# Down projection of a hybrid decoder: 16 groups of twelve matmuls for a tile in place of 24 of eight

## The edit

The 24 products of a unit feed the down projection in two halves of twelve instead of three thirds of eight: 16 groups of twelve matmuls, each with one add on VectorE. A group takes its weights from two neighbouring pieces, and the weights are laid out anew for that. A step of ACTB comes free after the last group of its half. In the timetable the first twelve up projections stand in one run in place of eight, and many places and assumed lengths are changed; the ring, the buffers and the other instructions are the same. The core of the diff (places of the first mixer slot and small offsets of the other engines are left out):

```diff
-SLOT_LENGTH = {0: 148.0, 1: 272.0, 2: 181.14, NSLOT - 1: 122.0}
+SLOT_LENGTH = {0: 152.49, 1: 283.1, 2: 181.14, NSLOT - 1: 125.67}
...
-        return dict(lru=lambda j, h: 9.05 * j, bd=9.0, sc=lambda i, h: 68.0 + 3.3 * i, gate=lambda j, h: 101.93 + 8.0 * j,
-                    out=lambda m, h: 171.39 + 13.5 * m)
-    return dict(lru=lambda j, h: 6.02 * j, bd=8.3, sc=lambda i, h: 20.0 + 5.6 * i, gate=lambda j, h: 92.02 + 4.38 * j,
-                out=lambda m, h: 124.0 + 6.7 * m)
+        return dict(lru=lambda j, h: 9.05 * j, bd=9.0, sc=lambda i, h: 69.6 + 3.3 * i, gate=lambda j, h: 101.93 + 8.11 * j,
+                    out=lambda m, h: 171.39 + 14.3 * m)
+    return dict(lru=lambda j, h: 5.42 * j, bd=8.41, sc=lambda i, h: 20.0 + 5.73 * i, gate=lambda j, h: 89.28 + 3.15 * j,
+                out=lambda m, h: 124.0 + 6.19 * m)
...
-        return dict(up=lambda j: 7.5 + 7.0 * j if j < 8 else 99.26 + 10.8 * (j - 8),
-                    dn=lambda q, m: (67.33 + 4.16 * m, 188.71 + 5.0 * m, 266.33 + 3.6 * m)[q])
+        return dict(up=lambda j: 7.5 + 8.13 * j if j < 12 else 165.0 + 8.0 * (j - 12),
+                    dn=lambda q, m: (120.0 + 6.0 * m, 266.89 + 3.82 * m, 267.38 + 3.6 * m)[q])
     if s == NSLOT - 1:
-        return dict(up=lambda j: 10.0 + 3.8 * j, dn=lambda q, m: (50.0 + 4.0 * m, 85.35 + 3.6 * m, 106.26 + 1.6 * m)[q])
-    return dict(up=lambda j: 9.0 + 6.06 * j if j < 8 else 78.0 + 6.36 * (j - 8), dn=lambda q, m: (70.0 + 3.0 * m, 132.87 + 4.76 * m, 181.0 + 2.2 * m)[q])
+        return dict(up=lambda j: 10.0 + 3.8 * j, dn=lambda q, m: (65.93 + 4.0 * m, 107.13 + 1.9 * m, 106.26 + 1.6 * m)[q])
+    return dict(up=lambda j: 9.15 + 6.06 * j if j < 12 else 90.6 + 5.51 * (j - 12), dn=lambda q, m: (104.0 + 5.5 * m, 180.46 + 2.4 * m, 180.47 + 2.53 * m)[q])
...
-                for i in range(24):
+                    rows.append((base + f["up"](j) + 1.91 * h, "u", u, j))
+                    rows.append((base + f["up"](j) + 1.59 * (h + n), "g", u, j))
+                for i in range(16):
                     rows.append((base + f["dn"](i // 8, i % 8) + 1.6 * h, "dn", u, i))
                 if u // NT == DEPTH - 1:
-                    rows.append((base + f["dn"](2, 7) + 9.0, "mmf", u, 0))
+                    rows.append((base + f["dn"](1, 7) + 9.0, "mmf", u, 0))
...
-    length = {"mm0": 1.6, "mm1": 0.33, "mm2": 0.4, "mmf": 0.4, "bd": 0.4, "out": 2.38}
+    length = {"mm0": 1.6, "mm1": 0.33, "mm2": 0.4, "mmf": 0.18, "bd": 0.4, "out": 1.58, "dn": 1.58}
...
-            return max(place, product.get((u, 8 * (i // 8) + 7), 1e9) + 1.9)
+            return max(place, product.get((u, 12 * (i // 8) + 11), 1e9) + 1.91)
...
-            return [P_DN + i]
+            return list(range(P_DN + 12 * i // 8, P_DN + (12 * i + 11) // 8 + 1))
...
-                    wt = piece(u, P_DN + i)
+                    wts = {pc: piece(u, pc) for pc in pieces_of("dn", u, i)}
                     if i % 8 == 0:
-                        pe.wait_ge(s_pool_act, count("act", u, 8 * q + 7))
-                    for k in range(8):
-                        ins = pe.matmul(PS[b][:, 0:w], lhsT=wt[:, k * 128:(k + 1) * 128],
-                                        rhs=ACTB[:, no[("act", u, 8 * q + k)] % NACT, 0:w], start=(k == 0), stop=(k == 7))
-                        if k == 0:
+                        pe.wait_ge(s_pool_act, count("act", u, 12 * q + 11))
+                    for n in range(12):
+                        f = 12 * i + n
+                        ins = pe.matmul(PS[b][:, 0:w], lhsT=wts[P_DN + f // 8][:, (f % 8) * 128:(f % 8 + 1) * 128],
+                                        rhs=ACTB[:, no[("act", u, 12 * q + n)] % NACT, 0:w], start=(n == 0), stop=(n == 11))
+                        if n == 0:
...
-                        g.wait_ge(s_pe_dn, count("dn", old, 8 * (k // 8) + 7))
+                        g.wait_ge(s_pe_dn, count("dn", old, 8 * (k // 12) + 7))
...
-    blocks = w_dn.reshape(L, 3, 8, 128, KD, 128).transpose(0, 1, 4, 3, 2, 5)
+    blocks = w_dn.reshape(L, 2, 12, 128, KD, 128).transpose(0, 1, 4, 2, 3, 5)
+    blocks = blocks.reshape(L, 24, 8, 128, 128).transpose(0, 1, 3, 2, 4)
```

More of the change, by code:

```diff
@@ L81, in mixer_places @@
     if s == 0:
-        return dict(lru=lambda j, h: (2.0 * j + 12.0 * h if j < 2 else 10.5 + 4.8 * (j - 2) + 7.15 * h), bd=8.0,
-                    sc=lambda i, h: (44.0, 56.94, 63.46, 73.89)[i // 3] + 1.7 * (i % 3) + 4.8 * h, gate=lambda j, h: 83.0 + 1.9 * j + 15.5 * h,
-                    out=lambda m, h: 107.0 + 3.2 * m + (14.5 + 0.2 * m) * h)
+        return dict(lru=lambda j, h: (2.0 * j + 12.0 * h if j < 2 else 10.5 + 4.8 * (j - 2) + 7.15 * h), bd=8.22,
+                    sc=lambda i, h: (44.0, 56.94, 63.46, 73.89)[i // 3] + 1.54 * (i % 3) + 4.8 * h, gate=lambda j, h: 83.0 + 2.2 * j + 14.7 * h,
+                    out=lambda m, h: 107.0 + 3.64 * m + (14.88 + 0.2 * m) * h)
@@ L105, in tensor_steps @@
     for u in (0, 1):
-        rows.append((-6.0 + 12.0 * u, "mm0", u, 0))
+        rows.append((-5.91 + 12.0 * u, "mm0", u, 0))
     for s in range(NSLOT):
@@ L118, in tensor_steps @@
                     rows.append((base + m["sc"](i, h), "sc", u, i))
-                rows.append((base + m["out"](7, h) + 6.62, "mm2", u, 0))
+                rows.append((base + m["out"](7, h) + 7.41, "mm2", u, 0))
             if s + 1 < len(PHASES):
                 for u in PHASES[s + 1]:
-                    rows.append((base + m["lru"](7, 0) + m["bd"] + 10.0, "mm1", u, 0))
+                    rows.append((base + m["lru"](7, 0) + m["bd"] + 11.13, "mm1", u, 0))
         if s >= 1:
@@ L127, in tensor_steps @@
                 for j in range(N_FF):
-                    rows.append((base + f["up"](j) + 1.6 * h, "u", u, j))
-                    rows.append((base + f["up"](j) + 1.6 * (h + n), "g", u, j))
-                for i in range(24):
+                    rows.append((base + f["up"](j) + 1.91 * h, "u", u, j))
+                    rows.append((base + f["up"](j) + 1.59 * (h + n), "g", u, j))
+                for i in range(16):
                     rows.append((base + f["dn"](i // 8, i % 8) + 1.6 * h, "dn", u, i))
                 if u // NT == DEPTH - 1:
-                    rows.append((base + f["dn"](2, 7) + 9.0, "mmf", u, 0))
+                    rows.append((base + f["dn"](1, 7) + 9.0, "mmf", u, 0))
     rows.sort(key=lambda r: r[0])
-    length = {"mm0": 1.6, "mm1": 0.33, "mm2": 0.4, "mmf": 0.4, "bd": 0.4, "out": 2.38}
+    length = {"mm0": 1.6, "mm1": 0.33, "mm2": 0.4, "mmf": 0.18, "bd": 0.4, "out": 1.58, "dn": 1.58}
     packed, begin, product, hold = [], {}, {}, [(0.0, 0.0)]
@@ L140, in earliest @@
         if kind == "dn":
-            return max(place, product.get((u, 8 * (i // 8) + 7), 1e9) + 1.9)
+            return max(place, product.get((u, 12 * (i // 8) + 11), 1e9) + 1.91)
         if kind == "u" and ups >= NGU:
             place = max(place, list(product.values())[ups - NGU] if len(product) > ups - NGU else 1e9)
-        before = {"bd": (("lru", u, i), 8.0), "mm2": (("out", u, 7), 5.4), "u": (("mm2", u, 0), 5.4), "g": (("u", u, i), 1.0),
-                  "out": (("gate", u, 7), 6.0), "mmf": (("dn", u, 23), 5.0)}.get(kind)
+        before = {"bd": (("lru", u, i), 7.63), "mm2": (("out", u, 7), 5.4), "u": (("mm2", u, 0), 5.4), "g": (("u", u, i), 1.0),
+                  "out": (("gate", u, 7), 6.0), "mmf": (("dn", u, 15), 5.0)}.get(kind)
         if before is None:
@@ L158, in tensor_steps @@
         if kind == "g":
-            t = now + 3.68
+            t = now + 3.6
             late = next((b for a, b in hold if a < t < b), None)
@@ L164, in tensor_steps @@
             hold.append((now + 1.2, now + (27.5 if u > 1 else 42.0)))
-            for n, key in enumerate([key for key in product if hold[-1][0] < product[key] - 0.62 < hold[-1][1]]):
+            for n, key in enumerate([key for key in product if hold[-1][0] < product[key] - 0.73 < hold[-1][1]]):
                 product[key] = hold[-1][1] + 2.9 + 1.4 * n
@@ L196, in timetable @@
         start = max(begin[("bd", u, 7)] for u in units) + 2.51
-        step = 1.68 if s else 1.27
+        step = 1.64 if s else 1.27
         ln_at = {}
@@ L200, in timetable @@
             first = start if h == 0 else ln_at[units[0]] + 8.3
-            ln_at[u] = first + 8 * step + (3.39 if s else 1.1)
+            ln_at[u] = first + 8 * step + (3.39 if s else 1.05)
             for j in range(8):
                 at("ACT", first + step * j, "exp", u, j)
-                at("ACT", first + step * (j + 1) + 0.05, "sqa", u, j)
+                at("ACT", first + step * (j + 1) + 0.01, "sqa", u, j)
                 at("POOL", first + step * (j + 1) + 0.6, "cl", u, j)
-                at("POOL", ln_at[u] + 2.65 + 3.95 * (j // 4) + (1.9 if j >= 4 else 0.9) * (j % 4), "qm", u, j)
+                at("POOL", ln_at[u] + 2.65 + 3.95 * (j // 4) + (1.75 if j >= 4 else 0.9) * (j % 4), "qm", u, j)
             for half in range(2):
```

(50 more changed lines are left out.)

## What the kernel has to compute

```python
D_MODEL, BATCH, SEQ, DEPTH, D_FF = 1024, 8, 4096, 2, 3072
for l in range(DEPTH):
    h = rms_norm(x, norm1_g[l])
    z = jnp.einsum('bsd,de->bse', h, w_in[l])             # 1024 -> 3584
    lru_x, lru_gate, sc_b, sc_c, sc_x = jnp.split(z, splits, axis=-1)
    lru_x = causal_dwconv(lru_x, lru_conv_w[l]) + lru_conv_b[l]
    y_lru = rg_lru(lru_x, ...) * jax.nn.gelu(lru_gate)
    y_sc = sc_b * causal_dwconv(sc_c * sc_x, sc_conv_w[l])
    x = x + jnp.einsum('bse,ed->bsd', jnp.concatenate([y_lru, y_sc], -1), w_out[l])
    h = rms_norm(x, norm2_g[l])
    u = causal_dwconv(jnp.einsum('bsd,df->bsf', h, w_up[l]), ffn_conv_w[l])   # 1024 -> 6144
    gate, up = jnp.split(u, 2, axis=-1)
    x = x + jnp.einsum('bsf,fd->bsd', jax.nn.gelu(gate) * up, w_down[l])      # 3072 -> 1024
return rms_norm(x, final_g)
```

## The kernel as it stood

| | before |
|---|---|
| time, median of 3 runs | 3313.9 us |
| profiled execution, its own time | 3313.8 us |
| its span on the slowest core | 3312.5 us |
| spans of the 8 cores | 3308.3 to 3312.5 us |
| mean granted TensorE clock | 0.989 to 0.991 |
| TensorE busy | 3224.1 us, 97% |
| VectorE busy | 2591.7 us, 78% |
| ScalarE busy | 1869.4 us, 56% |
| GpSimd busy | 1209.7 us, 37% |
| DMA | 629.83 MB, mean 190 GB/s |

### Its profile

The page is one execution under the profiler, slowest core; times in us unless marked ns, Lnnn a source line. Parts: engine busy times, 40 slices in busy tenths (PEclk is TensorE's granted clock), DMA queues, the critical chain, the costliest instruction groups (busy, mean ns, idle before and its releaser), DMA issues.

```text
span 3312.5 us, 51984 instructions; the slowest of 8 cores (3308.3 to 3312.5 us)
## 1 busy us (share of the span) xinstructions
PE 3224.1 (97%) x16566; PEld 1619.7 (49%) x16566; DVE 2591.7 (78%) x4002; ACT 1869.4 (56%) x3119; POOL 1209.7 (37%) x1280
## 2 busy tenths in 40 slices
PE   7899999999999999999999999999999999999998
PEld 3445554545444545454554544444444445444544
DVE  6776776787887778787778788887878787878776
ACT  6656446473645647474737375565747483746543
POOL 2545434334332524242423333342434242332432
PEclk8999999999999999999999999999999999999999
DMA  8677688787968778785656556565656565655654
GB/s 195 128 167 165 154 216 230 198 236 189 248 163 232 214 212 224 198 229 185 214 166 213 163 168 209 165 208 166 210 166 206 168 207 162 187 158 175 188 182 141
DMA packets 315322, 629.83 MB, mean 190 GB/s; under 512 B 36400, under 2 KB 36528, under 8 KB 313264
## 3 DMA queue, kind: packets, MB, share of 16 engines
q1 hardware_dynamic: 295056, 566.74, 55.1%
q0 software_dynamic: 20000, 59.78, 12.0%
HBM read 623.17 MB, written 92.34 MB: 216 GB/s over the span
## 4 chain that ended last, share of the span: by engine, by line
PE 70%; issue 10%; ACT 6%; DVE 6%; POOL 5%; DMA 2%; SPq 0%; POOLq 0%; ACTq 0%; DVEq 0%
PE PS L657 45%; PE PS L770 17%; PE PS L742 6%; POOL SQF L1120 2%; POOL ACTB L1177 1%; DVE HS L1038 1%; PE PS L667 1%; DMA X<-x_t 1%; DVE X L982 1%; ACT A L857 1%; DVE GU L1069 1%; DVE GU L1080 1%; ACT GU L903 1%; POOL SQB L1120 1%; PE PS L716 1%
## 5 line engine op out<-in xcount | busy, mean ns | idle before, releaser
L657 PE MATMUL PS<-HB,WR 128*128 128x458 bf16 (+2 forms) x6984 | 1429.3, 358 | 11.5 <-DVE GU L1080 7.0
L1177 POOL TENSOR_TENSOR ACTB<-GU 128x456 bf16<-128x456 f32 (+1 forms) x432 | 528.7, 1228 | 1410.1 <-ACT GU L917 1409.8
L657 PEld LDWEIGHTS PS<-HB,WR 128*128 128x128 bf16 x6984 | 684.2, 98 | 681.6 <-DVE GU L1080 7.5
L1069 DVE SCALAR_TENSOR_TENSOR GU<-PS,V,GU 128x456 f32<-128x456 f32 (+1 forms) x864 | 595.4, 690 | 234.6 <-ACT GU L903 215.1
L657 PE MATMUL PS<-HA,WR 128*128 128x459 bf16 (+3 forms) x3672 | 759.8, 358 | 1.9 <-DVE CT L1016 1.0
L770 PE MATMUL PS<-ACTB,WR 128*128 128x456 bf16 (+1 forms) x3456 | 708.1, 356 | 26.9 <-POOL ACTB L1177 22.3
L1080 DVE SCALAR_TENSOR_TENSOR GU<-PS,V,GU 128x456 f32<-128x456 f32 (+1 forms) x864 | 595.9, 690 | 166.9 <-ACT GU L911 136.2
L657 PEld LDWEIGHTS PS<-HA,WR 128*128 128x128 bf16 x3672 | 359.9, 98 | 357.1 <-issue 5.4
L770 PEld LDWEIGHTS PS<-ACTB,WR 128*128 128x128 bf16 x3456 | 335.8, 98 | 362.7 <-issue 33.7
L911 ACT ACTIVATE GU<-PS,V 128x456 f32<-128x456 f32 (+1 forms) x432 | 275.7, 638 | 345.9 <-PE PS L657 345.7
L917 ACT ACTIVATE GU<-GU 128x456 f32<-128x456 f32 (+1 forms) x432 | 248.0, 580 | 339.2 <-DVE GU L1080 336.6
(11 more groups left out here) (102 smaller groups left out, 2250.7 us busy)
## 6 DMA issues: line engine op xcount, KB each, us to landing
WR<-w_b SPq DMA_DIRECT2D x1792, 256.0 KB, 4.1
WR<-w_f POOLq DMA_DIRECT2D x112, 256.0 KB, 5.8
w_b<-WR SPq DMA_DIRECT2D x112, 256.0 KB, 5.1
w_b<-w_f POOLq DMA_DIRECT2D x112, 256.0 KB, 5.9
X<-x_t SPq DMA_DIRECT2D x36, 456.0 KB, 10.2
x_m<-X SPq DMA_DIRECT2D x36, 456.0 KB, 6.6
X<-x_m SPq DMA_DIRECT2D x36, 456.0 KB, 8.0
out_t<-X SPq DMA_DIRECT2D x36, 456.0 KB, 3.9
```

What stands on the lines that cost most here:

```text
L657: ins = pe.matmul(PS[b][:, 0:cn], lhsT=wt[:, k * 128:(k + 1) * 128], rhs=src[:, k, c0:c0 + cn], start=(k == 0), stop=(k == KD - 1))
L1069: ins = v.scalar_tensor_tensor(out=U(f)[:, 0:w], in0=PS[bank[("u", u, i)]][:, tap:tap + w], scalar=vcol(l, V_FCW + tap * N_UP + N_FF + i), ...
L1177: ins = g.tensor_tensor(out=ACTB[:, f % NACT, 0:w], in0=G(f)[:, 0:w], in1=U(f)[:, 0:w], op=ALU.mult)
```

## Measured

Change in run time: +1.1%.

The kernel became slower: a median of 3355.7 us against 3314.8 us, 40.9 us more. The forecast was 3305 us with a range up to 3324 us. The ratio to the kernel before is put at 1.0106, with a 95% interval of 1.006 to 1.0152; that of the two medians is 1.0123, inside the interval.

The account below looks back on a forecast made before the run. The prediction took TensorE, busy 97% of the span, to bound the kernel. It summed 3314 - 8 (small waits) - 6 (irregular wait) + 5 (last unit) = 3305 us, with a range of 3287 to 3324 us.

Parts of the forecast that it names:

- TensorE as the bound, with unchanged work: Whole kernel: TensorE is busy 97% of the span, its 3456 down-projection matmuls stay, so only idle time can be saved.
- Less VectorE work off the path: Down-projection adds: VectorE loses 8 of 24 a unit, 90 us of 2592, off the path as it is 78% busy.
- Small and irregular waits, 14 us off: TensorE waits: 8 us off small down-projection waits, 6 us as an even chance of losing one irregular wait with its clock dip.
- The end, 5 us on: Last unit: all 96 down matmuls left after the last up projection need the last product, a new wait of about 5 us.
- the list of what the change can reach: TensorE's 88 us idle: reachable are down-projection waits for GpSimd (17.0 us) and VectorE (4.1 us), and two irregular waits.
- The strongest way to the slower side: Twelve up projections run into ScalarE's logarithm-table stretch; banks stay full, 1 to 2 us more in 17 slots, about 3335 us.

## Afterwards

### Why the prediction was wrong

**TensorE as the bound, with unchanged work: right.** The 16566 matmuls stayed. Between its waits a late slot takes TensorE 178.0 us both before (179.88 less 1.88 of waits) and after (181.12 less 3.13). Groups of twelve have no price of their own: a down group of twelve took 2.31 us from start to start and one of eight before 1.54 us, 192.5 ns for each matmul of 456 columns in both. The Trainium skill, TensorE: Matmul & The Clock Gate, under "Wait — 56ns, not 53.3ns?", gives the columns over 2.4 GHz and 2.5 ns more, which is 192.5 ns; the trace agrees.

**Less VectorE work off the path: right.** VectorE's busy time fell by 132 us (2591.7 to 2459.8). The fewer adds are 79 us of that (257.8 to 178.4), where the forecast had 90, and multiplies of the first norm, which ran shorter, another 25 us (123.2 to 98.5). The kernel became slower all the same.

**Small and irregular waits, 14 us off: near in sum, not in its parts.** The forecast took 8 us off the small waits at starts of the down projection and 6 us for an even chance of losing one long wait. Between 500 and 3100 us all 21.1 us of these small waits went, and so did one long wait of 6.9 us. The other, of 7.0 us, came back as one of 6.7 us, in both kernels while VectorE works out constants of the second layer. But new waits of the projections came: 6.3 us in four places for a bank that VectorE's mixer step frees, and 5.8 us in 19 places for banks that its steps on GU free. A wait of 5.22 us near 3176 us, which the forecast left as it was, went as well. With both new costs below removed the kernel took 3303.0 us, 12 us under before, so the 14 us were about right as a sum, and partly by luck.

**The end, 5 us on: right.** The 96 last matmuls waited 4.07 us and ran 1.7 us longer at a lower clock. With two groups kept back for that moment the kernel took 5.6 us less.

**The step that failed: the list of what the change can reach.** Apart from the end of the kernel, the forecast's sum held only waits that the kernel before already had, and so put the norm sum at nothing. A new order makes new ones. This is the main cause of the slowdown: in 15 slots the norm sum now stands right behind the last output projection, where sixteen up matmuls stood between them before, and TensorE waits 2.37 us for VectorE, ScalarE and GpSimd to finish the last square. That is 35.5 us of waiting, and the clock fell behind 6 of these waits, about 1.7 us of slower matmuls each, some 46 us together. With the norm sum's two matmuls moved behind one input projection and one down group, and only the timetable places that hang on them moved along, the kernel took 3308.5 us in place of 3355.7 us. With them put right behind the last output projection in the kernel before, thirds and every other step in place, it took 3380.8 us in place of 3315 us. So the halves are not needed for the loss, and don't force it.

The seam could have been read from the diff. In the slots from the third on, the last up projection moved from place 173.4 (78.0 + 6.36 x 15) to 151.2 (90.6 + 5.51 x 11), while the last output projection stayed near 170 (170.9 to 167.3). The filler ahead of the norm sum had ended before it was wanted.

**The strongest way to the slower side: right side, wrong mechanism.** It was the run of twelve up projections filling the banks while ScalarE holds the logarithm table. It was priced at 1 to 2 us more in each of 17 slots. The waits of projections for banks of the GU steps were only 5.8 us in all between 500 and 3100 us, 0.5 us at most. Up projections waited longer, 1.4 to 2.0 us in four slots, for a bank of the mixer's gate, while VectorE was still at the scan for it; that is the mixer's bank and not a GU pair. The forecast gave slower a chance of 0.25, for a reason that hardly came up.

**Open.** How much of the 12 us comes from twelve-matmul groups, and how much from the new places of all other steps, no run tells apart.

The sum: 3314.8 - 12 + 47.2 + 5.6 = 3355.6 us, against 3355.7 us. The 12 us are what was left with both repairs, so that this comes out says only that the two costs add up.

### What to carry to other kernels

When a change reorders a kernel whose busiest engine is nearly always busy, don't only ask which present waits it shortens. Go through each short chain over other engines that this engine must wait out (here 2.6 us over three engines ahead of a norm) and check what independent work stands in it in the new order. Such a gap is cheap to repair by moving the waiting step behind something ready; and a planned length that looks false can't simply be corrected alone when the places were chosen with it: here that made the kernel 20 us slower still.

### What the runs showed of the hardware

A wait of TensorE of under 3 us can cost more than half its length on top. Of 15 waits of 2.37 us, 6 were followed by a stretch with a mean granted clock of 0.72 over 6 us, and with waits of 2.77 us at the same place it was 14 of 15. One stretch cost about 1.7 us of matmul time: sixteen matmuls took 4.94 us in place of 3.26 us. It differs from core to core: these counts are of the slowest core, and over all eight cores they run from 4 to 7 and from 10 to 14, with the same waits on each. Shorter waits can do it too. Of 12 waits of 2.08 us in the kernel with the longer assumed length, 6 were followed by such a stretch, and on the slowest core one of 1.97 us was followed by one in the kernel after and by none with the norm sum moved later. Between 500 and 3100 us, waits of 1.2 and 1.4 us were followed by none on the slowest cores.
